# One more batch between TensorE and its readers in the shared stage of a hybrid RG-LRU / attention / PEER kernel

### What does this kernel compute?

```python
def _rglru_coeffs(xr, gate_w, gate_b, lam):
    gates = jnp.einsum('blnd,nde->blne', xb, gate_w) + gate_b
    r, i = sigmoid(gates[..., :LRU_BLOCK]), sigmoid(gates[..., LRU_BLOCK:])
    log_a = -LRU_C * r * jax.nn.softplus(-lam)
    return jnp.exp(log_a), jnp.sqrt(-jnp.expm1(2.0 * log_a)) * i * xr
...
def chunk_fn(hc):                                   # _peer, 128 tokens
    q = (hc @ w_q).reshape(hc.shape[0], PEER_HEADS, 2, D_KEY_HALF)
    s = jnp.einsum('chpd,pnd->chpn', q, sub_keys)
    ...                                             # top 16 of each half, then of their 256 sums: idx, g
    u = jnp.take(u_tab, idx, axis=0)
    act = jax.nn.gelu(jnp.einsum('chkd,cd->chk', u, hc), approximate=False)
    return jnp.einsum('chk,chkd->cd', g * act, jnp.take(v_tab, idx, axis=0))
...
x = _post_norm(x, g1 * y_lat, ln_g[i, 0], ln_b[i, 0])
f_lat = _peer(x * (1.0 + sc2) + sh2, peer_w_q[i], peer_sub_keys[i], peer_u[i], peer_v[i])
```

### What was edited?

In `Recurrence`, the GELU of the gate branch and the forward scan move to the first piece of the step after, and with them every ScalarE and VectorE piece moves back by one. In `peer_context` the copies of queries and scores, the scaling of the turned tile and the recurrence start later by one or more batches (`LAG`); the recurrence begins at batch 19, where it was 15. Query weights 3 to 5 are requested ahead of modulation piece 2, and the later ones right behind a modulation piece. The norm's output and its transposed copy (`h2b`, `h2Tb`) have two buffers each.

```diff
@@ Recurrence.scalar
         for c in range(STEPS):
+            if 1 <= c <= NC:
+                gate(c - 1)
+            yield
             if c >= 2:
                 decays(c - 2, 0)
             yield
@@
             if c >= 2:
                 roots(c - 2)
-            yield
-            if c < NC:
-                gate(c)
             yield
@@ Recurrence.vector
         for c in range(STEPS + 1):
+            if c >= 3:
+                scan(c - 3, 0)
+            yield
             if c >= 3:
                 scan(c - 3, 1)
             yield
@@
             if c >= 2:
                 driven(c - 2, 1)
             yield
-            yield
-            if c >= 2:
-                scan(c - 2, 0)
             yield
@@ peer_context
-    Q_SLOTS, TURN_SLOTS = 2 * (PH - EARLY) + 1, 4
-    SCALED = Q_SLOTS + TURN_SLOTS
+    Q_SLOTS, LAG = 2 * (PH - EARLY) + 3, 2
+    SCALED = Q_SLOTS + KC // 2 + LAG
@@
-        g1, h2b = span(5120, D), span(11264, D)
-        h2Tb, sc2 = span(17408, D).rearrange("p (k n) -> p k n", k=KC), span(18432, D)
+        g1, h2b = span(5120, D), [span(11264, D), span(3072, D)]
+        h2Tb, sc2 = [span(n, D).rearrange("p (k n) -> p k n", k=KC) for n in (17408, 4096)], span(18432, D)
@@ SyncE
+                for h in range(EARLY, 2 * EARLY):
+                    load_wq(h)
                 for n in range(2, PIECES):
-                    if n % 2 == 0 and EARLY + n // 2 - 1 < PH:
-                        load_wq(EARLY + n // 2 - 1)
                     load_mod(n)
+                    if n % 2 == 0 and 2 * EARLY + n // 2 - 1 < PH:
+                        load_wq(2 * EARLY + n // 2 - 1)
@@ VectorE
-                        if j == 0 and 1 <= g <= GROUPS:
+                        if j == 1 and 1 <= g <= GROUPS:
                             add_rows(g - 1)
@@ ScalarE
                 def latent_post():
-                    for _ in range(2 * LT + 2):
+                    for _ in range(2 * LT + LAG + 1):
                         yield
@@
                 def background():
-                    for h in range(EARLY, PH):
-                        if h > EARLY:
-                            copy_scores(h - 1)
+                    for h in range(EARLY, PH + 3):
+                        if h >= EARLY + 3:
+                            copy_scores(h - 3)
                         yield
-                        copy_qT(h)
-                        yield
-                    copy_scores(PH - 1)
-                    yield
+                        if EARLY < h <= PH:
+                            copy_qT(h - 1)
+                        if h < PH + 2:
+                            yield
@@ TensorE
-                            if h and t >= 2:
-                                turn(t - 2)
+                            if h and t == LT - 1:
+                                turn(0)
                             yield
-                    yield
-                    turn(LT - 2)
-                    yield
-                    yield
-                    turn(LT - 1)
+                    for t in range(1, LT):
+                        yield
+                        turn(t)
+                        yield
 
                 def background():
-                    for h in range(EARLY, PH):
-                        if h > EARLY:
-                            score(h - 1)
-                        queries(h, 0)
+                    for h in range(EARLY, PH + 2):
+                        if h >= EARLY + 2:
+                            score(h - 2)
+                        if h < PH:
+                            queries(h, 0)
                         yield
-                        queries(h, 1)
+                        if h == PH + 1:
+                            break
+                        if h < PH:
+                            queries(h, 1)
                         yield
-                    score(PH - 1)
-                    yield
                     for k in range(0, KC, 2):
                         turn_latent(k)
                         turn_latent(k + 1)
+                        yield
+                    for _ in range(LAG):
                         yield
```

More of the change, by code:

```diff
@@ L1627, in peer_context @@
         wo_in = [s.sem(f"wo_in{h}") for h in range(2)]
-        g1_in, sc2_in, ln1_in, o_ps, r_done, p_step, p_var, p_root, h2_ready, turn_ps, turn_done, h2_out, h2T_out = (
+        g1_in, sc2_in, ln1_in, o_ps, r_done, p_step, p_var, p_root, h2_ready, turn_ps, turn_done = (
             s.sem(n) for n in ("g1_in", "sc2_in", "ln1_in", "o_ps", "r_done", "p_step", "p_var", "p_root", "h2_ready", "turn_ps",
-                               "turn_done", "h2_out", "h2T_out"))
+                               "turn_done"))
+        h2_out, h2T_out = ([s.sem(f"{n}{u}") for u in range(2)] for n in ("h2_out", "h2T_out"))
         def q_bank(h):
@@ L1688, in _ @@
                     sp.wait_ge(h2_ready, t + 1)
-                    sp.dma_start(h2[t], h2b).then_inc(h2_out, 16)
+                    sp.dma_start(h2[t], h2b[t % 2]).then_inc(h2_out[t % 2], 16)
                     sp.wait_ge(turn_done, t + 1)
-                    sp.dma_start(h2T[t], h2Tb).then_inc(h2T_out, 16)
-                sp.wait_ge(h2_out, 16 * LT)
-                sp.wait_ge(h2T_out, 16 * LT)
+                    sp.dma_start(h2T[t], h2Tb[t % 2]).then_inc(h2T_out[t % 2], 16)
+                for u in range(2):
+                    sp.wait_ge(h2_out[u], 16 * LT // 2)
+                    sp.wait_ge(h2T_out[u], 16 * LT // 2)
             @block.gpsimd
@@ L1800, in modulate @@
                     def modulate(t):
[L1801 to L1805, removed]
+                        if t >= 2:
+                            dve.wait_ge(h2_out[t % 2], t // 2 * 16)
+                            dve.wait_ge(turn_ps, t - 1)
+                        p_steps.link(dve, nc.vector.tensor_tensor(h2b[t % 2], x[:, CTX_TILES + t, :], sc2, ALU.mult))
+                        nc.vector.tensor_tensor(h2b[t % 2], h2b[t % 2], sh2, ALU.add).then_inc(h2_ready, 1)
                     for t in range(LT):
@@ L1935, in turned @@
                     act.wait_ge(turn_ps, t + 1)
-                    if t:
-                        act.wait_ge(h2T_out, 16 * t)
-                    nc.scalar.copy(h2Tb, acc[:, 0].rearrange("p b (k c) -> p (b k) c", c=P)).then_inc(turn_done, 1)
+                    if t >= 2:
+                        act.wait_ge(h2T_out[t % 2], t // 2 * 16)
+                    nc.scalar.copy(h2Tb[t % 2], acc[:, 0].rearrange("p b (k c) -> p (b k) c", c=P)).then_inc(turn_done, 1)
                 def background():
-                    for h in range(EARLY, PH):
-                        if h > EARLY:
-                            copy_scores(h - 1)
+                    for h in range(EARLY, PH + 3):
+                        if h >= EARLY + 3:
+                            copy_scores(h - 3)
                         yield
-                        copy_qT(h)
-                        yield
-                    copy_scores(PH - 1)
-                    yield
+                        if EARLY < h <= PH:
+                            copy_qT(h - 1)
+                        if h < PH + 2:
+                            yield
                     for k in range(0, KC, 2):
@@ L2011, in turn_latent @@
                         pe.wait_ge(qT_copied, PH)
+                        pe.wait_ge(sc_ready, PH - 1)
+                    if k == 3:
                         pe.wait_ge(sc_ready, PH)
@@ L2043, in turn @@
                         for k in range(KC):
-                            last = nc.tensor.transpose(acc[:, 0, k // 4, (k % 4) * P:(k % 4 + 1) * P], h2b[:, k * P:(k + 1) * P], ident)
+                            last = nc.tensor.transpose(acc[:, 0, k // 4, (k % 4) * P:(k % 4 + 1) * P], h2b[t % 2][:, k * P:(k + 1) * P], ident)
                         last.then_inc(turn_ps, 1)
```

### What does the profiler show before the change?

How to read it: one execution, slowest core, us unless ns; L and a number is a source line. 1 busy time by engine, 2 the same in 40 slices (tenths; PEclk the granted TensorE clock), 3 DMA queues, 4 the chain that set the end, 5 groups by cost and what they waited for, 6 DMA issues and landing times. The chain is left out here.

```text
span 4436.2 us, 36421 instructions
## 1 busy us (share of the span) xinstructions
PE 3606.2 (81%) x10512; PEld 1765.3 (40%) x10512; DVE 2876.0 (65%) x7005; ACT 1260.3 (28%) x3004; POOL 1475.3 (33%) x1312
## 2 busy tenths in 40 slices
PE   6967799998968878888888777887888888887776
PEld 3744244433434434433433234445443443443332
DVE  2443467767556777777777764635777777777775
ACT  2611144444112222222222221331222222222221
POOL 0011232323213444444444440001444444444443
PEclk8988899998989999999999999998999999999999
DMA  7548888988779999999999992115999999999998
GB/s 307 208 190 312 323 333 316 347 309 355 286 284 370 395 400 406 408 406 409 409 411 405 421 414 111 62 50 226 365 411 411 407 412 412 407 413 405 408 420 343
DMA packets 234914, 1518.09 MB, mean 342 GB/s; under 512 B 25216, under 2 KB 29952, under 8 KB 66016
## 3 DMA queue, kind: packets, MB, share of 16 engines
q0 software_dynamic: 185856, 1346.50, 75.3%
q1 hardware_dynamic: 48800, 169.24, 9.9%
q10 hardware_dynamic: 64, 0.10, 0.0%
HBM read 1503.06 MB, written 12.68 MB: 342 GB/s over the span
## 5 line engine op out<-in xcount | busy, mean ns | idle before, releaser
L1559 PE MATMUL peer_acc<-peer_ring,peer_diag 128*128 128x512 f32 x4096 | 1972.8, 630 | 497.6 <-ACT peer_diag L1454 497.1
L1323 POOL DMA_INDIRECT peer_ring<-in_uv,peer_idx x1024 | 1191.1, 1163 | 1553.4 <-PE peer_acc L1559 1163.2
L1373 DVE SCALAR_TENSOR_TENSOR peer_ring<-peer_ring,peer_h2b 128x1024 f32<-128x1024 f32 x1024 | 1237.8, 1223 | 431.5 <-DMA peer_ring<-in_uv,peer_idx 419.8
L1559 PEld LDWEIGHTS peer_acc<-peer_ring,peer_diag 128*128 128x128 f32 x4096 | 785.7, 200 | 1580.2 <-issue 865.4
L2090 PE MATMUL both_acc<-both_ring,both_diag 128*128 128x512 f32 x1024 | 496.2, 631 | 100.2 <-ACT both_diag L1897 100.1
L1447 ACT ACTIVATE peer_gelu<-peer_dots 128x2 f32<-128x2 f32 x512 | 104.4, 204 | 1648.1 <-DVE peer_ring L1373 1647.2
L1706 POOL DMA_INDIRECT both_ring<-in_uv,both_idx x256 | 268.4, 1048 | 889.4 <-PE both_acc L2090 618.7
L1454 ACT ACTIVATE peer_diag<-eye_sb,peer_weight 128x128 f32<-128x128 f32 x1024 | 355.3, 394 | 117.0 <-DVE peer_weight L1392 114.9
L2090 PEld LDWEIGHTS both_acc<-both_ring,both_diag 128*128 128x128 f32 x1024 | 200.4, 202 | 387.1 <-issue 239.6
L1755 DVE SCALAR_TENSOR_TENSOR both_ring<-both_ring,carry_h 128x1024 f32<-128x1024 f32 x256 | 303.7, 1220 | 27.5 <-DMA both_ring<-in_uv,both_idx 25.5
L1523 PEld LDWEIGHTS peer_scorer<-peer_h2Tb,peer_wq 128*128 128x128 f32 x2048 | 253.5, 198 | 76.6 <-issue 76.6
(11 more groups left out here) (254 smaller groups left out, 3283.3 us busy)
## 6 DMA issues: line engine op xcount, KB each, us to landing
front_work<-in_mod_w SPq DMA_DIRECT2D x12, 2048.0 KB, 14.6
carry_region<-in_mod_w SPq DMA_DIRECT2D x24, 1024.0 KB, 8.8
carry_region<-in_w_in SPq DMA_DIRECT2D x40, 512.0 KB, 7.4
peer_wq<-in_peer_wq SPq DMA_DIRECT2D x16, 1024.0 KB, 13.9
peer_ring<-in_uv,peer_idx POOLq DMA_INDIRECT x1024, 10.4
carry_region<-in_gate_w SPq DMA_DIRECT2D x12, 768.0 KB, 6.6
carry_region<-in_peer_wq SPq DMA_DIRECT2D x8, 1024.0 KB, 12.5
front_work<-in_lru_w_out SPq DMA_DIRECT2D x1, 5120.0 KB, 16.3
```

What stands on the lines that cost most here:

```text
L1323: pool.indirect_dma_start(out=ring[:, k % RING, :], out_offset=None, in_=a["uv"], in_offset=bass.IndirectOffsetOnAxis(ap=idx[u][:, k:k + 1 ...
L1373: nc.vector.scalar_tensor_tensor(row, row, 1.0, h2b[tu][:], ALU.mult, ALU.mult, accum_out=dots[u][:, k:k + 1]).then_inc(dot_done, 1)
L1559: last = nc.tensor.matmul(acc[:, t % 2, h, :], diag[:, k % RING, :], ring[:, k % RING, D + h * HALF:D + (h + 1) * HALF], start=g % PH == 0 ...
```

### What were the times without the change?

| what | before |
|---|---|
| time, median of 3 (range) | 4447.82 us (4430.75 to 4449.13) |
| profiled execution: time / span | 4437.84 us / 4436.2 us |
| TensorE matmul busy, whole span | 3606.2 us (81%) |
| VectorE / ScalarE / GpSimd busy | 65% / 28% / 33% |
| granted TensorE clock, whole span | 0.939 of full speed |
| DMA, whole span | 1518.09 MB, mean 342 GB/s |
| expert matmuls of the shared stage | 1024, first at 292.4 us, last at 1297.9 us |
| expert matmuls of the shared stage, idle before them for the diagonal | 100.1 us |

### What was expected?

TensorE was taken to bound the shared stage. Savings of 50, 20 and 16.7 us sum to 87; less 25 for transfers and 12 for copies, plus 20 for clock, net 70 off 4447.8: 4378 us, range 4330 to 4425.

### Did it help?

Run time went down by 2.4%.

| | before | after |
|---|---|---|
| time, median (range, runs) | 4445.0 us (4430.75 to 4449.13, 4) | 4336.44 us (4321.92 to 4340.2, 4) |
| ratio, 95% interval | | 0.9755 (0.9723 to 0.9787) |
| span of the profiled execution | 4436.2 us | 4338.5 us |
| first expert matmul of the shared stage starts | 292.4 us | 293.6 us |
| granted clock, whole span | 0.939 | 0.943 |

The kernel became 108.6 us faster. Between the two profiled executions the stage lost 107.0 us, from its first expert matmul to its last, while all that lies behind it took 8.1 us more (3137.4 and 3145.5 us).

A forecast was written before the change was run, and what follows sets the result against it.

The forecast's parts named there:

- Mechanism of the late diagonal: Shared stage: ScalarE idles 4.58 us for gate products, so the diagonal ends late and TensorE waits 1.32 us; two batches behind avoids this.
- Half of the diagonal waits go, 50 us: Shared stage: of TensorE's 100.1 us of waits for diagonals, reads two batches behind remove half, 50 us.
- 12 us more for ScalarE's copy in the same batch as the turn: Last batches of the shared stage: ScalarE's copy of the turned tile costs perhaps 3 us for each of four tiles.
- Weights in time, 37 us, less 25 us given back to transfers: Shared stage: earlier query weights save 20 us, the later recurrence 16.7; nearly full transfers, mainly in the first stretch, take back 25.
- The clock gives back 20 us: First stretch of the shared stage: the granted clock of 0.88 rises with fewer gaps and gives back some 20 us.

### Why was the prediction right or wrong?

The measured outcome is a gain of 108.6 us (4445.0 to 4336.44), where 4378 us and a gain of 70 were forecast. Its main cause is the distance: with the recurrence's ScalarE and VectorE pieces put back to one batch behind TensorE, and all else as in the changed kernel, it took 4386.96 us. That is 50.5 us above the changed kernel, or 53 us of the gain when each kernel is counted from the runs of the old one made beside it; the batches of the recurrence (24 to 103 of the stage's 128) took 52.5 us more. The second cause is the order of the weight requests: with the old order put back alone it took 4371.58 us, 35 to 37 us lost by the same two counts, all in the first 24 batches. Starting the recurrence four batches later in the old kernel, with nothing else changed, gave 9 us. About 9 us are left for what no run changed by itself and for how the parts act on one another. The way and the range were right; the size was short by 39 us, and one step had the wrong sign.

- **Mechanism of the late diagonal: right.** The step said that ScalarE idles for gate products that TensorE has just ended, and then has exponentials and table loads ahead of the next batch's GELU. With one batch of distance ScalarE idles 4.58 us and TensorE then 1.33; with two neither idles at such a piece. Over the recurrence ScalarE's waits for gate products are 58.2 us with one and 18.1 with two, so they shrink and do not all go. In the changed kernel TensorE's waits for diagonals in the recurrence (batches 24 to 103) were 14.6 us, with the distance undone 50.2.
- **Half of the diagonal waits go, 50 us: right in size, but the distance in the recurrence brought only part of it.** 100.1 us became 45.6, 54.5 less. With the recurrence put back to one batch behind they were 80.7, so 35.1 us hang on that distance. Of the rest, 10.8 us went in the first 24 batches, where the query pieces stand two behind as well, and 9.6 in the last 24, where the turns judged in the next point stand; neither has been run by itself.
- **12 us more for ScalarE's copy in the same batch as the turn (the transposing of a tile of the norm's output on TensorE): the step that failed.** The cost is there: after the four turns TensorE waits 3.54, 3.54, 2.15 and 2.13 us for a diagonal, 11.4 in all. Two of them, in the changed kernel:

```profile
1135.72 3.70 PE L2099 MATMUL both_acc<-both_ring,both_diag 128*128 128x512 f32 x8 [3.54 <-ACT both_diag L1901]
1169.67 7.13 PE L2099 MATMUL both_acc<-both_ring,both_diag 128*128 128x512 f32 x16 [2.15 <-ACT both_diag L1901]
```

But the kernel before paid 6.12 us after each of three of its four turns, 18.4 in all. The step charged the new cost without asking what the old turns cost, so a saving of 7 us was booked as a loss of 12. The trace of the kernel before shows why its turns were dear: with one buffer for the norm's output, VectorE could not write the next tile before TensorE had turned the last one. VectorE's next multiply waited 7.07 us for it, then a multiply, an add and the batch's two dot products stood ahead of the GELU. No run changed the buffers alone, so that they are the cause is read from this trace and not tested (timeline):

```profile
1194.93 1.04 PE L2044 MATMUL both_acc<-eye_sb,carry_region 128*128 128x128 f32 x8
1196.10 1.23 DVE L1804 TENSOR_TENSOR carry_region<-x_all,carry_region 128x1024 f32<-128x1024 f32 x1 [7.07 <-PE both_acc L2044]
...
1200.91 0.20 ACT L1890 ACTIVATE both_gelu<-both_dots 128x2 f32<-128x2 f32 x1 [13.86 <-DVE both_ring L1755]
...
1202.09 4.38 PE L2090 MATMUL both_acc<-both_ring,both_diag 128*128 128x512 f32 x5 [6.12 <-ACT both_diag L1897]
```

- **Weights in time, 37 us, less 25 us given back to transfers: right in kind, the second term too large.** The waits for query and input weights (23.9 and 16.7 us) went to nothing, and those for modulation weights rose by 17.8 us, from 13.7 to 31.5. The first 24 batches are now as full of transfers as was feared (DMA share 0.99, before 0.82). But no diagonal waits came in return there (21.0 us before, 10.2 after), so 22.8 us stayed where 12 were expected. The 17.8 is no firm figure: with the recurrence put back and the same order of requests, modulation weights took 21.7 us.
- **The clock gives back 20 us: right in kind, too small.** TensorE's matmuls in the stage took 29.9 us less; the granted clock rose from 0.86 to 0.93 in the first 24 batches and from 0.97 to 0.99 in the recurrence. The prediction looked for it in the first stretch alone. With the distance undone, the recurrence has 35.6 us more of waits and 16.0 us more of matmul time. About 2.5 us of the 16.0 are not clock: there are 25 more waits, and the eight matmul records of a batch take 3.70 us behind a short one instead of 3.60.

The sum of the parts: 54.5 + 22.8 + 29.9 = 107.2 us. The prediction had 38 for the first (50 less 12), 12 for the second and 20 for the third; the missing 37.5 us are 16.5, 11 and 10. The stage lost 107.0 us.

The Trainium skill, on the page "TensorE: Matmul & The Clock Gate", section "HAM oscillation — how this bites in real kernels", says that waits for transfers between groups of matmuls let the gate fall to half rate, so that the next group starts cold. The trace with the old order of requests put back agrees: sixteen records of query matmuls took 3.62 us coming from work, and 6.58 after a wait of 10.35, at a granted clock of 0.56.

### What carries over to other kernels?

Where a gather ring and a background share the engines, count for each reader how many batches it stands behind its writer: at one, a reader on ScalarE stands still until TensorE is done and the next batch's GELU queues behind it; at two, the same work in the same order left TensorE 36 us less idle over 80 batches. Price a removed wait of TensorE at more than its length where it lets the clock fall: here the waits that the distance took away were worth 1.47 times their length (52.5 us for 35.6), and those that the order took away 1.47 times in the changed kernel (36.7 for 25.0) and 1.26 times in the old one (28.8 for 22.9). These are figures of this kernel, from one profiled execution each. And before charging a new cost to a change, read what the old code paid at the same spot.

### What did the runs show of the hardware?

TensorE's clock has two levels, 1.2 and 2.4 GHz, and a granted clock of 0.86 is the mean of a stretch that was at the lower one for a part of it. A wait need not be long to cost clock: in the recurrence with one batch of distance no wait was longer than 3.9 us, and the stretch was granted 0.97 where with two batches it had 0.99. But not every wait costs it: behind one of 2.26 us a batch's eight records took 3.70 us at a granted clock of 1.00, behind one of 3.90 us they took 6.39 us at 0.57 (both with one batch of distance):

```profile
970.93 3.70 PE L2100 MATMUL both_acc<-both_ring,both_diag 128*128 128x512 f32 x8 [2.26 <-ACT both_diag L1902]
1032.78 6.39 PE L2100 MATMUL both_acc<-both_ring,both_diag 128*128 128x512 f32 x8 [3.90 <-ACT both_diag L1902]
```

A table load of ScalarE shows as 1.28 us, and the next function starts right behind it: with the gate products' second tanh begun at 871.83 us and 0.68 us long, the load starts at 872.53 and the exponential at 873.83. The Trainium skill, on the page "ScalarE: Activation LUTs", section "What ACT_TABLE_LOAD costs", gives about 1283 ns for the load and about 1380 ns of drain, 2.66 us for each switch. The trace agrees with the first. A second term of that size is not in these rows: from the end of one function to the start of the next the switch takes 1.32 us, about half of 2.66, and the measurement decides:

```profile
871.83 0.68 ACT L286 ACTIVATE carry_region<-both_side,carry_gbias 128x512 f32<-128x512 f32 x1
872.53 1.28 ACT L289 ACT_TABLE_LOAD   x1
873.83 0.81 ACT L289 ACTIVATE carry_region<-carry_region,carry_decay 128x512 f32<-128x512 f32 x1
```

These last rows are of the kernel with the recurrence put back to one batch behind.
